# Moving the page compression behind the convolution, with five z products late and a one-pass mask and maximum

## The edit

The convolution comes first and the compression between the output products and the attention layer's projections. The input, then the convolution's weights are loaded first by SyncE, small parameters by ScalarE's queue; the compression's weights are loaded once the convolution's sums are ready. The z products of tiles 3, 7, 11, 13 and 15 run after the last tile's a product, the last of them after the statistics' products. The convolution's loops over channel tiles are unrolled. The gathers bring the rows in another order over the partitions, so that the 32 x 32 transposes read and write runs of 32 elements; there are four to a half instead of two. Both differences of both halves are on VectorE. The gathers of the first request are issued during the second column half of the output products, those of the second request after it; the first transposes lie among the last residual additions. The constant from `pe . w1` is made by VectorE and two products with ones instead of 32 products. In the attention units one instruction adds a wide mask, negates and takes the minimum, and the exponential has scale -1.

```diff
+LATE = (3, 7, 11, 13, 15)
+EARLY = CT - len(LATE)
...
         def _(sp):
             sp.dma_start(pages[:, :], page_table.rearrange("(o b) n -> o (b n)", o=1)).then_inc(s_pg, 16)
...
+            sp.dma_start(xr[:, 0:4, :], x_prompt[0].rearrange("(t p) m -> p t m", p=P)).then_inc(s_x, 16)
+            sp.dma_start(xr[0:64, 4, :], x_sample.rearrange("b t m -> (b t) m")).then_inc(s_x, 16)
...
+            sp.wait_ge(z_ps, z_turn(CT - 2) + 1)
+            sp.wait_ge(a_ps, CT)
+            for c in range(RING):
+                load_half(c)
+            sp.wait_ge(sums_ready, 1)
             for st_ in range(2):
                 for tl in range(TL):
                     for dh in range(2):
                         sp.dma_start(wc[tl * 32:tl * 32 + 32, st_].rearrange("p j (th dh) h -> p dh (j th) h", dh=2)[:, dh],
                                      cmp_w1[0, st_].rearrange("(a tl) (dh dl) h -> tl dh dl a h", tl=TL, dh=2)[tl, dh]
                                      ).then_inc(s_wc, 16)
...
+            sp.wait_ge(z_ps, z_turn(7) + 1)
+            sp.dma_start(gain, ln_g[0:1, :].broadcast_to([P, DM])).then_inc(s_ln, 16)
+            sp.dma_start(offs, ln_b[0:1, :].broadcast_to([P, DM])).then_inc(s_ln, 16)
+            for c in range(RING, CT):
+                sp.wait_ge(ring_used, c - RING + 1)
+                load_half(c)
...
+            sp.wait_ge(xt_ready, 8 * (NB - 1))
             with sp.Fori(0, 3) as it:
                 for k in range(KT):
                     sp.wait_ge(ring_used, it * RING + (used + k + 1))
                     sp.dma_start(ring[:, k], w_in[k * P:(k + 1) * P, bass.ds(it * 512 + DM, 512)]).then_inc(ring_in[k], 16)
...
-            for b in range(NB):
-                pool.wait_ge(next_diff, 2 * b + 2)
-                pool.tensor_tensor(xt[:, 1, 0], xt[:, 1, 0], xt[:, 1, 1], ALU.subtract).then_inc(pair_diff[1], 1)
-                if b + 2 < NB:
-                    load_chunks(b + 2)
...
+            def load_chunks(b):
+
+                for j in range(2):
+                    for i in range(8):
+                        col = (2 * b + j) * 8 + i
+                        pool.indirect_dma_start(xc[b % 2][:, j, i], None, token_rows,
+                                                bass.IndirectOffsetOnAxis(row_ids[:, col:col + 1], 0)).then_inc(xc_in[b % 2], 16)
+
+            pool.wait_ge(s_rows, 1)
+            pool.wait_ge(ring_used, CT)
+            load_chunks(0)
+            pool.wait_ge(o_ps, 2 * TT - 1)
+            load_chunks(1)
+            for b in range(2, NB):
+                pool.wait_ge(xt_ready, 8 * (b - 1))
+                load_chunks(b)
...
+                for j in range(2):
+                    for dh in range(2):
+                        src = xc[b % 2][:, j].rearrange("p i (k g e d) -> p k e i g d", k=2, g=NKV, e=2)[:, s, dh]
+                        dst = xt[s].rearrange("p a (th e) (g j n) -> p e j (a th) g n", e=2, g=NKV, j=2)[:, dh, j]
+                        dve.transpose(dst, src).then_inc(xt_ready, 1)
...
+            def differences(b, s):
+
+                n = 2 * b + s
+                dve.wait_ge(xt_ready, 4 * n + 4)
...
+                dve.wait_ge(next_diff, n + 1)
+                dve.tensor_tensor(xt[s][:, 0], xt[s][:, 0], xt[s][:, 1], ALU.subtract).then_inc(pair_diff, 1)
...
+            turn_chunks(0, 0)
+            dve.wait_ge(o_ps, 2 * TT - 1)
+            differences(0, 0)
+            residual(dve, ch, TT - 1, 1, bank[TT - 1], 2 * TT)
+            normalise(dve, ch, TT - 1, 32, 2)
+            transposed_copy(dve, TT - 2, 0, x1_ps, x1_ev, xT, X1_PAIRS)
+            turn_chunks(0, 1)
+            differences(0, 1)
             transposed_copy(dve, TT - 1, 0, x1_ps, x1_ev, xT, X1_PAIRS)
+            for b in range(1, NB):
+                for s in range(2):
+                    join(b - 1, s)
+                    turn_chunks(b, s)
+                    differences(b, s)
...
-                            at_tri = ch.mark(dve.tensor_tensor(bank[u % 3][:, n - P:n], bank[u % 3][:, n - P:n], tri, ALU.add))
...
-                            dve.tensor_reduce(ust[:, u % 4:u % 4 + 1], bank[u % 3][:, 0:n], AX, ALU.max, negate=True
-                                              ).then_inc(u_mx, 1)
+                            n = (UNITS[u][1] + 1) * P
+                            dve.tensor_tensor_reduce(bank[u % 3][:, 0:n], bank[u % 3][:, 0:n], wide[:, TP - n:TP], -1.0, BIG,
+                                                     ALU.add, ALU.min, ust[:, u % 4:u % 4 + 1]).then_inc(u_mx, 1)
...
+                if ct not in LATE:
+                    product(2, ct, z_ps)
+            for n, ct in enumerate(LATE):
+                if n == len(LATE) - 1:
+
+                    pe.wait_ge(sums_ready, 1)
+                    pe.wait_ge(uo_ready, CT)
                     for h in range(2):
+                        pe.matmul(bank[4 + h][:, 0:HALF], ones, y_sum[:, h * HALF:(h + 1) * HALF], start=True, stop=True)
+                        last = pe.matmul(bank[6 + h][:, 0:HALF], ones, y_sq[:, h * HALF:(h + 1) * HALF], start=True, stop=True)
+                    last.then_inc(st_sum, 1)
+                product(2, ct, z_ps)
```

More of the change, by code:

```diff
@@ L53, with z_before, z_turn, product_place @@
 ARENA = 53056
+LATE = (3, 7, 11, 13, 15)
+EARLY = CT - len(LATE)
+def z_before(ct):
+    return sum(c not in LATE for c in range(ct))
+def z_turn(ct):
+    return EARLY + LATE.index(ct) if ct in LATE else z_before(ct)
+def product_place(part, ct):
+    if part == 2 and ct in LATE:
+        return 2 * CT + z_turn(ct)
+    return 2 * ct + part + z_before(ct)
+PLACE = {product_place(part, ct): (part, ct) for ct in range(CT) for part in range(3)}
 UNITS = [(g2, i, br, c) for c in range(2) for g2 in range(2) for i in range(TP // P) for br in range(2)]
@@ L145, in build_program @@
         usc = at(65.5, 2 * 64).rearrange("p (c n) -> p c n", c=2)
-        sgl = at(198, TOK)
+        sgl = [at(k, TOK) for k in (198, 202.5)]
         acc = at(200.25, TOK)
@@ L232, in build_program @@
         next_diff = sem("next_diff")
-        pair_diff = [sem(f"pair_diff{w}") for w in range(2)]
+        pair_diff = sem("pair_diff")
+        row_parts = sem("row_parts")
         mid_ps = sem("mid_ps")
@@ new lines, in _ @@
+            sp.dma_start(xr[0:64, 4, :], x_sample.rearrange("b t m -> (b t) m")).then_inc(s_x, 16)
+            w_conv = conv_w_in[0].rearrange("(k p) n -> p k n", p=P)
+            for ct in range(CT):
+                c = ct % 2
+                if ct >= 2:
+                    sp.wait_ge(a_ps, ct - 1)
+                    if ct - 2 not in LATE:
+                        sp.wait_ge(z_ps, z_turn(ct - 2) + 1)
+                for part in (1, 0):
+                    sp.dma_start(wi[:, c, part], w_conv[:, :, part * DIN + ct * P:part * DIN + ct * P + P]).then_inc(wi_in[c], 16)
+                sp.dma_start(z_weights(ct), w_conv[:, :, 2 * DIN + ct * P:2 * DIN + ct * P + P]).then_inc(wi_in[c], 16)
+                sp.dma_start(st[0:120, c],
+                             state_conv[0].rearrange("(h b) t n -> (b t) h n", h=2)[:, :, ct * P:ct * P + P]
+                             ).then_inc(wi_in[c], 16)
@@ L714, in _ @@
-            ch.enter(base + CT * PER)
+            for ct in range(CT):
+                c = ct % 2
+                if ct:
+                    pool.wait_ge(conv_s, ct)
+                else:
+                    pool.wait_ge(s_aev, 2)
+                pool.wait_ge(st_up, 2 * ct + 2)
+                base = ch.n
+                for n in range(TS):
+                    ch.mark(pool.tensor_tensor(terms[:, :, n, 0:TAPS], ups[c][:, :, n:n + TAPS],
+                                               pars[:, ct:ct + 1, 0:TAPS].broadcast_to([P, NB, TAPS]), ALU.mult))
+                ch.mark(pool.tensor_copy(terms[:, :, :, TAPS], pars[:, ct, TAPS + 3:TAPS + 4].rearrange(
+                    "p (b n) -> p b n", b=1).broadcast_to([P, NB, TS])))
+                pool.wait_ge(pool_s, ch.n)
+                flat = terms.rearrange("p b n k -> p (b n) k")
+                for half in (16, 8, 4, 2):
+                    ch.link(pool.tensor_tensor(flat[:, :, 0:half], flat[:, :, 0:half], flat[:, :, half:2 * half], ALU.add))
+                pool.tensor_tensor(y[:, ct, TP:TOK], flat[:, :, 0], flat[:, :, 1], ALU.add).then_inc(conv_s, 1)
+                pool.wait_ge(conv_s, ct + 1)
+                pool.wait_ge(conv_done, ct + 1)
+                ch.mark(pool.tensor_tensor(square, y[:, ct], y[:, ct], ALU.mult))
+                ch.mark(pool.tensor_tensor(y_sum, y_sum, y[:, ct], ALU.add))
+                pool.wait_ge(pool_s, ch.n)
+                ch.link(pool.tensor_tensor(y_sq, y_sq, square, ALU.add))
@@ L798, in _, with z_out @@
-            act.sem_inc(z_free, 1)
-            act.sem_inc(st_up, 1)
-            act.sem_inc(uo_ready, 1)
-            act.sem_inc(state_out[0], 32)
-            act.sem_inc(state_out[1], 32)
-            act.wait_ge(s_cb, 1)
+            act.wait_ge(s_aev, 2)
+            def z_out(ct):
```

(179 more changed lines are left out.)

466 lines of the change are left out of this document (166 added, 300 removed).

## The computation

```python
# layer 0: convolution mixer, D_IN = 2048, 31 taps
h = x @ w_in + b_in                       # (576, 1024) x (1024, 6144)
a, gl, z = split(h, 3)
u = a * sigmoid(gl)
y = depthwise_conv(concat(state, u), dw_w) + dw_b
y = layer_norm(y, ln_g, ln_b)
y = silu(y) * silu(z)
x = layer_norm(ALPHA * x + y @ w_out)

# layer 1: the past keys and values, compressed; they depend on the cache only, not on x
past = cache_kv[page_table]               # 8 requests x 16 pages x 128 tokens
for seq, w1, w2 in ((keys, ...), (values, ...)):
    chunks = seq in chunks of 16 tokens
    h = pe . w1 + b1 + chunks[n] . w1[0] + chunks[n + 1] . w1[1]
    compressed[n] = silu(h) @ w2          # n = 0 .. 126
# then attention: compressed, selected and window branches, each with mask and softmax
```

## Where the time went without the edit

| what | value |
|---|---|
| time, median of three (lowest, highest) | 1670.05 us (1669.83, 1671.71) |
| the profiled execution's own time; its span | 1670.63 us; 1669.0 us |
| busy share of the span: PE, DVE, ACT, POOL | 88%, 59%, 22%, 33% |
| granted TensorE clock, mean over the span | 0.952 |
| PE busy in 100 to 150 us; in 300 to 500 us; in 680 to 720 us | 42.38 of 50; 199.19 of 200; 8.86 of 40 |
| POOL busy in 100 to 150 us | 41.29 of 50 |
| DVE busy in 100 to 150 us; in 500 to 660 us | 38.21 of 50; 150.09 of 160 |
| one difference on DVE, 2,016 or 2,048 elements (mean) | 2.27 us, 2.29 us |
| one join on DVE, two to a half (mean) | 0.41 us, 0.42 us |
| attention units, 1152 to 1322 us: mask, maximum on DVE (mean) | 0.295 us, 0.489 us |

### Its profile

How to read it: one execution, slowest core, us unless ns; L and a number is a source line. 1 busy time by engine, 2 the same in 40 slices (tenths; PEclk the granted TensorE clock), 3 DMA queues, 4 the chain that set the end, 5 groups by cost and what they waited for, 6 DMA issues and landing times.

```text
span 1669.0 us, 24610 instructions
## 1 busy us (share of the span) xinstructions
PE 1468.2 (88%) x7529; PEld 1033.1 (62%) x7529; DVE 982.2 (59%) x1934; ACT 369.0 (22%) x856; POOL 542.4 (33%) x634
## 2 busy tenths in 40 slices
PE   0498988999999999579989999988999978999897
PEld 0476777777777777334434375476788755666553
DVE  0388787399999999792330100127778764555425
ACT  0011111212211221130000000123667642333300
POOL 7068884255665566461000000002000014333100
PEclk9999999999999999789989999978999998999889
DMA  7334443223322334405002262203000026655511
GB/s 215 106 101 151 152 143 110 55 59 84 84 72 53 84 84 163 164 26 201 0 0 75 61 181 57 41 4 106 2 1 2 1 93 203 196 189 171 147 54 44
DMA packets 154650, 155.76 MB, mean 93 GB/s; under 512 B 46630, under 2 KB 131081, under 8 KB 154377
## 3 DMA queue, kind: packets, MB, share of 16 engines
q1 hardware_dynamic: 135110, 100.21, 20.6%
q0 software_dynamic: 16384, 50.35, 9.3%
q10 hardware_dynamic: 3080, 4.31, 0.8%
HBM read 148.02 MB, written 16.38 MB: 98 GB/s over the span
## 4 chain that ended last, share of the span: by engine, by line
PE 71%; POOL 9%; DVE 8%; issue 6%; SPq 3%; ACT 1%; DMA 1%; POOLq 0%; DVEq 0%; ACTq 0%
PE bank L1500 22%; PE bank L397 8%; POOL arena L669 7%; PE bank L1676 5%; PE bank L1700 4%; PE bank L1582 4%; PE bank L1535 3%; PE bank L1815 3%; PE bank L1551 3%; PE bank L1742 3%; PE bank L1786 3%; SPq L509 2%; PE bank L1690 2%; POOL arena L677 2%; PE bank L1763 2%
## 5 line engine op out<-in xcount | busy, mean ns | idle before, releaser
L1500 PE MATMUL bank<-arena 128*128 128x288 f32 x1536 | 378.0, 406 | 0.8 <-DVE arena L366 0.8
L1500 PEld LDWEIGHTS bank<-arena 128*128 128x128 f32 x1536 | 289.3, 190 | 78.2 <-issue 0.9
L1108 DVE SCALAR_TENSOR_TENSOR bank<-arena,bank 128x512 f32<-128x512 f32 x448 | 296.3, 749 | 0.0
L669 POOL DMA_INDIRECT arena<-in_cache_kv_dram,arena x128 | 143.7, 1123 | 40.0 <-issue 37.7
L397 PE MATMUL bank<-arena 128*128 128x512 f32 x320 | 142.2, 603 | 1.9 <-DVE arena L1173 1.1
L1035 DVE STREAM_TRANSPOSE arena<-arena 128x2048 f32<-128x2048 f32 x32 | 115.8, 3691 | 30.8 <-DMA arena<-in_cache_kv_dram,arena 30.8
L739 POOL MEMSET arena<- 128x1024 f32 x1 | 1.0, 952 | 364.5 <-ACT arena L931 364.5
L397 PEld LDWEIGHTS bank<-arena 128*128 128x128 f32 x320 | 60.8, 193 | 82.2 <-issue 80.3
L787 POOL DMA_DIRECT2D arena<-in_cache_kv_dram x128 | 71.4, 558 | 99.0 <-issue 99.0
L1676 PE MATMUL bank<-arena 128*128 128x128 f32 (+3 forms) x256 | 99.1, 475 | 1.6 <-DVE arena L1243 1.6
L695 POOL TENSOR_TENSOR arena<-arena 128x248 f32<-128x248 f32 x128 | 81.4, 675 | 33.5 <-ACT arena L861 27.3
(11 more groups left out here) (242 smaller groups left out, 2251.5 us busy)
## 6 DMA issues: line engine op xcount, KB each, us to landing
arena<-in_conv_w_in_dram SPq DMA_DIRECT2D x48, 512.0 KB, 5.1
arena<-in_cache_kv_dram SPq DMA_DIRECT2D x128, 128.0 KB, 2.4
arena<-in_cache_kv_dram POOLq DMA_DIRECT2D x128, 128.0 KB, 2.9
arena<-in_nsa_w_in_dram SPq DMA_DIRECT2D x64, 128.0 KB, 2.4
arena<-in_cache_win_dram SPq DMA_DIRECT2D x16, 512.0 KB, 4.0
out_dram<-in_cache_win_dram SPq DMA_DIRECT2D x1, 8064.0 KB
arena<-in_nsa_w_in_dram SPq DMA_DIRECT2D x24, 256.0 KB, 3.5
arena<-in_conv_w_out_dram SPq DMA_DIRECT2D x16, 256.0 KB, 6.1
```

Source lines behind the costliest of these rows:

```text
L669: pool.indirect_dma_start(xc[:, b % 2, n], None, token_rows, bass.IndirectOffsetOnAxis(row_ids[:, col:col + 1], 0)).then_inc(xc_in[b % 2], 16)
L1108: ch.mark(dve.scalar_tensor_tensor(op if k == TAPS - 1 else part, src, w, part, ALU.mult, ALU.add))
L1500: last = pe.matmul(bank[pair + h][:, 0:HALF], wi[:, c, part, k], xT[:, k, h * HALF:(h + 1) * HALF], start=k == 0, stop=k == KT - 1)
```

## On the chip

New time over old: 0.9495, so faster.

The changed kernel took 1587.01 us, the median of four runs (1581.02 to 1588.21); the kernel before took 1669.94 us in runs beside it. The ratio is 0.9495, with a 95% interval of 0.9469 to 0.952. The profiled execution has a span of 1586.6 us against 1669.0, 82.4 less.

| stage | before, us | after, us | difference |
|---|---|---|---|
| until the first convolution product | 305.18 | 31.09 | -274.1 |
| from there to the first output product | 416.05 | 404.56 | -11.5 |
| from there to the first projection, with the compression after | 138.94 | 343.60 | +204.7 |
| from there to the end | 808.83 | 807.35 | -1.5 |

The account below looks back on a forecast made before the run. The prediction took TensorE to bound most of the kernel, GpSimd the page compression. Its terms: 1670 - 269 - 26 + 194 + 4 - 3 = 1570 us, range 1548 to 1600 with 8 chances in 10.

Parts of the forecast that it names:

- the convolution's start: Head of the kernel: only input, its transposes and parameters precede the first convolution product, at 36 us; 269 us off the path.
- The compression's return: Between output products and projections: the compression returns whole, 194 us plus 4 for its weights' loading.
- the pace: Compression: without its subtraction GpSimd needs 23.7 us a batch; eight batches make 190 us.
- the 22 to 24 that the prediction gave it: Compression: TensorE needs six products of about 3.64 us, 22 to 24 us a batch with the small ones.
- 4 us of fill: Start of the returned compression: the fill hides under the output products, except 4 us.
- its eighth request: Compression: the last of eight batches counted at GpSimd's 23.7 us each, 190 us in all.
- The 4 us for the compression weights beside the output weights: Output products: compression weights now load beside the output weights, which may cost 4 us more.
- The prediction's way to a slower time: Compression: half-length transposes still take 3.69 us each, 41 us a batch, 138 more, about 1708 us; slower had chance 0.03.
- "I take 26 off": Convolution's tail, 677.12 to 721.23 us: five late z products fill TensorE's wait, 26 of 44 us off.
- The one-pass mask and maximum: Attention units, mostly TensorE on the chain: a shorter mask and maximum gives 3 us at most.

## Looking back

### Why the prediction was right in total, and which step failed

**The main cause: 45 us of the start are gone.** In the old order no page was transposed before 71.2 us: the first pages' data, the compression weights, a constant and two sums came first; after the compression the input took another 5.1 us. The new order starts its convolution at 31.1 us; the compression weights are loaded in the convolution's tail, and the constant is made under the output products. That is 45.2 of the 82.4 us. An experiment shows 26 of them: with the weights loaded in two transfers and most of the constant left out, the kernel before took 26.1 us less, for first transposes 25.8 us earlier, so that part was on the path one to one. The transposes then waited for the first gathers' data, until 45.4 us. The other 19 us are read from the traces: 45.4 and 5.1 for the input, against 31.1. The prediction had the convolution's start at 36 us and 269 us off the path; it came at 31.1, 274.1 off.

**The compression's return: expected at 198 us, measured at 204.7.** The order of things was as forecast: it lies whole between the output products and the projections, GpSimd sets its pace, and the first request's gathers hide; those of the second start at 566.83, when the last output product is done with the memory that they fill. The term that was off is the pace, forecast at 23.7 us a request from the mean gather of the old stretch, with issue, and measured at 25.1 (591.49 to 717.05 us over five requests). In the old stretch three differences a request ran on VectorE and the mean gather took 1.183 us; now four run there, and it takes 1.257. A gather that starts while a difference runs ends some 0.8 us after it, at 2.0 to 2.8 us for 0.95. With the differences cut to an eighth the mean gather fell to 0.962 us, and the kernel by 25.9 us; TensorE then set a pace of 22.4 us a request, within the 22 to 24 that the prediction gave it. So the subtraction's 4.54 us left GpSimd, and some 1.4 came back in longer gathers and their issue.

The Trainium skill states such a lock in "SBUF — State Buffer", section "SBUF: two separate sides": a VectorE instruction with two inputs in SBUF and a GpSimd instruction that reads SBUF share a pair of ports, and whichever starts first holds it for its whole length.
That the total for the compression came out near is in part luck. The prediction counted eight requests at GpSimd's pace and 4 us of fill, 194 us. Measured were seven requests of gathers, 176.9 us (from the end of the output products, 566.56, to the last gather at 743.47), and 35.8 us in which the last request's data land and its transposes, differences and products run, less the 9.2 us that the last tile's norm and transposes took there before: 203.5. The prediction has no term for that end; its eighth request stood in for it. The 4 us for the compression weights beside the output weights were not needed: the output products took 1.1 us more.

Against the old compression 25.4 us are won all the same. With GpSimd's 4.54 us subtraction back in the changed kernel, the pace returned to the old 27.8 us a request and the stretch took 12.1 us more, so about half is that move. Of the other half 9.2 us are read from the traces: the last tile's norm and transposes, which followed the output products alone, now run beside the gathers (574.07 to 581.2 us on VectorE), and the chain there holds gathers only. The 4 us left no run separates. The contiguous transposes are no part of it: with the scattered ones back, the stretch was 344.0 us for 343.6. The prediction's way to a slower time, pieces half as long at the old 3.69 us each, did not come: they took 1.21.

**The step that failed: "of the 44 us" between the last tile's gating and the first output product "I take 26 off".** (The gating is the step on VectorE that forms the taps' input from the products a and gl.) The prediction gave no working for the 26. That stretch was not shortened; it grew from 44.1 to 50.2 us (385.42 to 435.65). It is a chain of 31 taps on VectorE, sums on GpSimd, statistics and norm, and TensorE's idle time in it costs nothing: with every z product made in its own tile the stretch took 44.1 us as well. What the late z products bring lies ahead of it: with less work for TensorE in the loop the tiles go, from the fourth on, at VectorE's 22.28 us instead of TensorE's 23.7, and the last gating comes 354.3 us after the first convolution product instead of 371.9, 17.6 us earlier. Of these, 6.1 are given back in the tail, because the norm's square root stands on ScalarE behind the output of the last late z. With the square root moved ahead of it (and a copy of the last tile's sample inputs ahead of the late z, which showed no gain), the tail was 43.1 us, and the kernel 7.7 us faster. Net the stage won 11.5 us; with no z late it took 415.6 us and the kernel 9.2 us more than the changed one.

**The one-pass mask and maximum:** at most 3 us were forecast, and the whole part from the first projection to the end is 1.5 us shorter. No run has the mask alone. With the old mask that part took 808.8 and 809.3 us in two traces; with the new one 806.7 to 807.5 in five and 799.5 in a sixth. In the attention units the chain is 92% TensorE before and 93% after.

In sum: 5.1 us better at the start, 14.5 worse in the convolution, 6.7 worse in the compression and 1.5 worse in the attention layer make 17.6 us more than the forecast 1570, beside 1587.0 measured.

### What to carry to other kernels

A stage that needs only stored data belongs under a stage that another engine bounds, but first look for what is idle at the start: loads and constants of the first stage cost their full time there, and here, moved behind the convolution, next to nothing. An idle engine beside the chain is no place for a gain: the late work that filled TensorE's wait helped only through the load that it took off the loop before, and it must not stand ahead of the chain's next step in any engine's order. When work moves from one engine to another, count what it does to the engines beside it; a subtraction taken off GpSimd still held up its gathers.

### What the runs showed of the hardware that was not expected

- An indirect gather of 128 rows takes GpSimd 0.95 us and 0.30 us of issue when left alone; when it started while a VectorE difference with two inputs in SBUF ran, it took 2.0 to 2.8 us. Four such differences a request, of 2.26 to 2.29 us each, cost some 5 us of GpSimd's time.
- VectorE's transposes of 32 x 32 blocks took 3.70 us for 2,048 elements with scattered writes and 1.21 us for 1,024 with runs of 32, so 1.81 against 1.18 ns an element.
- In one stretch of the attention layer TensorE stood still for 4.18 us and then had a granted clock of 0.50, that is 1.2 of 2.4 GHz, for 4 us; with one difference put back on GpSimd, and the same instructions in that layer, the same stretch had the full clock. The layer took 807.4 us in the one and 799.5 in the other, at a mean clock of 0.94 and some 736 us of TensorE's work in both: what differed is its idle time.
